# Decoder layer on eight cores: the scaled output mix stays in PSUM for the residual addition

### What does this kernel compute?

```python
mix = jnp.concatenate([fox_o, mlstm_o], axis=-1) @ w_out[l]
x = x + gt1 * rmsnorm(mix, g_post_mix[l])

h = rmsnorm(x, g_pre_ffn[l]) * (1.0 + sc2) + sh2
u = causal_dwconv(h @ w_up[l], ffn_conv_w[l], ffn_conv_b[l])
ua, ub = jnp.split(u, 2, axis=-1)
y = (jax.nn.silu(ua) * ub) @ w_down[l]
x = x + gt2 * rmsnorm(y, g_post_ffn[l])
```

### What was edited?

The scaled mix is written back to the PSUM banks that it was read from. The residual addition reads it there and writes the sum to `X1`. The wait for the store of the old `X1` moves behind the mix, and TensorE waits for the addition, not for the mix, before it fills a pair of banks again.

```diff
@@ pe_c @@
                             if t >= 3:
-                                pe.wait_ge(s_xm, t - 2)
+                                pe.wait_ge(s_x1, t - 2)
@@ dve_c @@
                             if t == 0:
                                 dve.wait_ge(s_bc, 64)
+                            mix = PSALL[:, 1024 * (t % 3): 1024 * (t % 3 + 1)]
+                            dve.scalar_tensor_tensor(mix, mix, SS[:, 32 + t: 33 + t], BC[0][:], ALU.mult, ALU.mult).then_inc(s_xm, 1)
                             if t >= 3:
                                 dve.wait_ge(s_xs[t % 3], 16 * (t // 3))
-                            dve.scalar_tensor_tensor(X1[t % 3][:], PSALL[:, 1024 * (t % 3): 1024 * (t % 3 + 1)],
-                                                     SS[:, 32 + t: 33 + t], BC[0][:], ALU.mult, ALU.mult).then_inc(s_xm, 1)
                             dve.wait_ge(s_xm, t + 1)
                             dve.wait_ge(s_xt[t % 4], 16 * (t // 4 + 1))
-                            dve.tensor_tensor(X1[t % 3][:], X1[t % 3][:], XT[t % 4][:], ALU.add).then_inc(s_x1, 1)
+                            dve.tensor_tensor(X1[t % 3][:], mix, XT[t % 4][:], ALU.add).then_inc(s_x1, 1)
@@ pe_u @@
                             if w == 0:
-                                pe.wait_ge(s_xm, 16)
+                                pe.wait_ge(s_x1, 16)
```

### What did one profiled run look like?

How to read it: one execution, slowest core, us unless ns; L and a number is a source line. 1 busy time by engine, 2 the same in 40 slices (tenths; PEclk the granted TensorE clock), 3 DMA queues, 4 the chain that set the end, 5 groups by cost and what they waited for, 6 DMA issues and landing times.

```text
span 1054.0 us, 15846 instructions; the slowest of 8 cores (1047.8 to 1054.0 us)
## 1 busy us (share of the span) xinstructions
PE 923.5 (88%) x5237; PEld 442.9 (42%) x5237; DVE 684.9 (65%) x740; ACT 527.6 (50%) x849; POOL 297.8 (28%) x283
## 2 busy tenths in 40 slices
PE   0669998999689787975886799999999999999997
PEld 0224444554234353443343344444444444444443
DVE  6445637999577586867799477777777777222222
ACT  1135448999565564555688444445445445111111
POOL 5010011210003472473255245554433343100000
PEclk9779999999889898998999799999999999999999
DMA  9984018782504300122776145444322220242331
GB/s 181 186 208 88 2 19 131 110 132 30 1 11 108 53 2 11 31 43 40 238 212 210 30 80 80 80 73 79 60 41 40 40 35 7 90 146 103 120 120 60
DMA packets 40269, 87.75 MB, mean 83 GB/s; under 512 B 7840, under 2 KB 8096, under 8 KB 39936
## 3 DMA queue, kind: packets, MB, share of 16 engines
q0 software_dynamic: 21456, 41.59, 25.4%
q1 hardware_dynamic: 18736, 45.15, 14.2%
HBM read 111.12 MB, written 16.79 MB: 121 GB/s over the span
## 4 chain that ended last, share of the span: by engine, by line
PE 69%; DVE 9%; issue 8%; DMA 6%; ACT 4%; POOL 1%; SPq 1%; another core or an unknown queue 1%; DVEq 0%; ACTq 0%; POOLq 0%
PE ps L1304 29%; PE ps L1380 14%; PE ps L797 5%; PE ps L409 4%; PE ps L424 4%; PE ps L331 3%; DMA sb_wa<-wada 3%; PE ps L809 2%; PE ps L339 2%; DVE sb_BCE L607 2%; DMA sb_OT<-xT 2%; DVE sb_x1C L1245 2%; ACT sb_ptf L488 1%; DVE sb_Ym L1089 1%; PE ps L817 1%
## 5 line engine op out<-in xcount | busy, mean ns | idle before, releaser
L1304 PE MATMUL ps<-sb_BIGA,sb_AR 128*128 128x512 bf16 x1408 | 305.7, 380 | 0.0
L1337 DVE SCALAR_TENSOR_TENSOR sb_AR<-ps,sb_smalls,sb_AR 128x1024 f32<-128x1024 f32 (+2 forms) x176 | 225.7, 1283 | 87.6 <-ACT sb_AR L1313 77.4
L1304 PEld LDWEIGHTS ps<-sb_BIGA,sb_AR 128*128 128x128 bf16 x1408 | 138.2, 98 | 167.1 <-issue 2.1
L1313 ACT ACTIVATE sb_AR<-ps,sb_smalls 128x1024 f32<-128x1024 f32 x88 | 106.0, 1204 | 158.8 <-PE ps L1304 158.8
L1380 PE MATMUL ps<-sb_wd,sb_G 128*128 128x512 bf16 x704 | 152.1, 379 | 0.0
L488 ACT ACTIVATE sb_ptf<-ps 128x512 bf16<-128x512 f32 (+1 forms) x288 | 136.4, 738 | 16.5 <-PE ps L409 9.8
L607 DVE RECIPROCAL sb_BCE<-ps 64x512 f32<-64x512 f32 x32 | 107.4, 3355 | 32.4 <-DMA sb_KZ<-sb_BCE 17.8
L1291 POOL TENSOR_TENSOR sb_G<-sb_AR 128x2048 bf16<-128x2048 f32 x22 | 99.7, 4532 | 71.8 <-DVE sb_AR L1337 71.8
L409 PE MATMUL ps<-sb_AR,sb_KZ 128*128 128x512 bf16 (+1 forms) x320 | 109.8, 355 | 9.3 <-ACT sb_ptf L488 8.1
L424 PE MATMUL ps<-sb_ptf,sb_VA 128*128 128x512 bf16 (+1 forms) x320 | 108.5, 356 | 3.4 <-DVE sb_OT L609 2.6
L1380 PEld LDWEIGHTS ps<-sb_wd,sb_G 128*128 128x128 bf16 x704 | 68.9, 98 | 83.1
(11 more groups left out here) (169 smaller groups left out, 1124.1 us busy)
## 6 DMA issues: line engine op xcount, KB each, us to landing
sb_AR<-wup POOLq DMA_DIRECT2D x44, 256.0 KB, 3.8
sb_wa<-wada POOLq DMA_DIRECT2D x36, 256.0 KB, 4.9
sb_OT<-xT SPq DMA_DIRECT2D x4, 2048.0 KB, 17.9
sb_xtC<-x SPq DMA_DIRECT2D x16, 512.0 KB, 5.5
x1s<-sb_x1C SPq DMA_DIRECT2D x16, 512.0 KB, 5.7
sb_BIGA<-x1s SPq DMA_DIRECT2D x16, 512.0 KB, 4.3
out<-sb_BIGA SPq DMA_DIRECT2D x16, 512.0 KB, 2.9
sb_FW<-wfm POOLq DMA_DIRECT2D x24, 256.0 KB, 6.3
```

Source lines behind the costliest of these rows:

```text
L1304: ii = pe.matmul(PS[4 * (w % 2) + blk], W[w % 4][:, kc * 128:(kc + 1) * 128], hblk(kc, blk), start=(kc == 0), stop=(kc == 7))
L1313: act.activation(ACC[w % 3][:, hf * 1024:(hf + 1) * 1024], PSALL[:, o + hf * 1024: o + (hf + 1) * 1024], AF.Identity, bias=smalls[:, C_FCB ...
L1337: dve.scalar_tensor_tensor(ACC[w % 3][:, lo:hi], PSALL[:, o + lo - sh: o + hi - sh], smalls[:, C_FCW + ch * 3 + tap: C_FCW + ch * 3 + tap ...
```

### What were the times without the change?

| | us |
|---|---|
| median of 3 runs (1059.52 to 1062.76) | 1060.59 |
| the profiled execution, its own time | 1055.56 |
| its span, slowest core (cores 1047.8 to 1054.0) | 1054.0 |
| TensorE busy | 923.5 |
| VectorE busy | 684.9 |
| ScalarE busy | 527.6 |
| GpSimd busy | 297.8 |
| stage of the output projection, first matmul to the first of the up-projection | 498.9 to 589.0 |

### What did the forecast say?

VectorE was taken to bound the output projection, then ScalarE at 4.43 us a tile. Savings of 4.4 us from tiles, 1.0 from the last addition and 0.7 from lag make 6.1 us: 1054.5 us predicted, between 1051 and 1058.5.

### Did it help?

Run time went down by 0.65%.

The changed kernel takes 1052.99 us (median); the kernel before, measured beside it, 1059.62 us. The ratio is 0.9935, 95% interval 0.9925 to 0.9944: faster by 0.65%, 6.9 us. The ratio is taken over the fast runs alone, so it differs a little from the quotient of the two medians, which stand 6.6 us apart. The profiled execution took 1051.92 us (cores 1044.7 to 1050.4 us); its slowest core is core 7, that of before was core 1.

What follows compares the result with a forecast made beforehand.

Steps and rivals of the forecast that it cites:

- VectorE sets the pace before: Output projection, kernel before: VectorE's three passes follow each other with only a 0.17 us wait, 4.84 us a tile.
- A PSUM source escapes the hold: VectorE's scaled mix, with PSUM and SBUF inputs, takes 1.27 us although GpSimd starts inside it; the changed addition should match.
- Afterwards ScalarE is the limit, at 4.43 us a tile: Output projection after the change: VectorE's period falls to some 3.8 us, so ScalarE's own work, 4.84 - 0.41 us, limits.
- The sum, 6.1 us: Predicted saving in the output projection: 4.4 us over about 11 tiles, 1.0 us last addition, 0.7 us VectorE's lag.
- VectorE's lag behind ScalarE at the end: End of the output projection: VectorE's delay behind ScalarE, by estimate 0.7 us, would be gone.
- The later return of the banks costs nothing: TensorE fills three pairs of PSUM banks, and an addition ends well over a period before its pair is wanted: no cost.
- The other side: VectorE's mix reading and writing one PSUM bank takes 2.5 us, a tile about 5.1 us, time 1064 us; slower given 0.06.
- TensorE's own need: Output projection: TensorE waited 0.78 us in each 4.84 us period, so it was said to need 4.06 us a tile.

### Why was the prediction right?

The main cause, shown: in the kernel before, VectorE's residual addition read two SBUF tensors and was held by GpSimd's shift addition; with the mix left in PSUM it is not. The addition fell from 2.27 to 1.22 us, the tiles of the stage from 4.84 us to mostly 4.32, the stage from 89.9 to 83.0 us, and the kernel from 1059.62 to 1052.99 us. With the changed order kept and only that operand put back in SBUF, the addition was 2.27 us, a tile 4.84 us, and the ratio to the kernel before 0.9986 (0.9953 to 1.0019). With the kernel before kept and GpSimd's addition replaced by a fill that reads nothing, the addition with two SBUF inputs took 1.22 us in all 16 tiles and the stage 80.2 us.

The Trainium skill's page "SBUF — State Buffer" (Who interferes with whom) states that a VectorE instruction with two SBUF inputs contends with a GpSimd instruction that reads SBUF, and not with one that only writes. The runs agree on both: held additions took 2.27 us, and an addition that began inside a GpSimd fill took 1.22 us. The rule that the prediction took from the same section of the Trainium skill, that a VectorE instruction with at most one SBUF input does not contend, is stated there for instructions outside VectorE's two-port modes; no run here tests that condition.

- *VectorE sets the pace before.* Right. More closely, it was a ring of two engines: GpSimd's pass (2.35 us), the addition that ends 1.08 us after it, the normalising pass (1.27 us, begun 0.08 us before the end shown for the addition), and 0.22 us until GpSimd starts again; that is 4.84 us, the full time of a tile. The mix ended 1.4 us before GpSimd's pass did, so its length did not count.
- *A PSUM source escapes the hold.* Right, but the row it was read from could not show it: that mix began 0.29 us before GpSimd's pass. In the changed kernel the addition begins 1.7 us after the start of GpSimd's pass, while it still runs, and takes 1.22 us.
- *Afterwards ScalarE is the limit, at 4.43 us a tile.* The engine was right, the size a little off. ScalarE runs without a wait for another engine from tile to tile, and VectorE waits 0.44 us for it; with half of its second square left out, two tiles in three followed at 3.9 us. A tile takes 4.32 us: the prediction took off only the wait of 0.41 us, but when no wait stands there the next ScalarE instruction also starts about 0.1 us before the end shown for the one in front (copy 549.25 to 550.26, square from 550.16).
- *The sum, 6.1 us: 4.4 from ScalarE's shorter tiles, 1.0 from the last addition, 0.7 from VectorE's lag behind ScalarE at the end.* From the two traces: over the 11 tiles between the first square of tile 4 and that of tile 15, 53.23 us before and 48.07 us after, so 5.16 us (the mean after is 4.37 us, since two tiles took 4.59); tile 4 came 0.14 us later, counted from the first matmul; the mix of the last tile follows its square by 1.89 us and not 2.62, 0.73 us; its addition is 1.04 us shorter. Together 6.8 us, against the 6.9 us of the stage; so the term of the tiles was 0.8 us too small, and the other two fit. The forecast of 1054.5 us started from 1060.59 us; measured beside the changed kernel, the kernel before took 1059.62 us.
- *The later return of the banks costs nothing.* Right. In the changed kernel TensorE waits, from tile 4 on, only for GpSimd, and with the late return and the addition held as before the stage was the old one, 89.3 to 90.0 us. The margin was not "well over a period", though: the addition of tile 10 ended at 554.74 us and the matmuls of tile 13, which need its banks, began at 559.20 us, 4.5 us later with tiles of 4.32 us.
- *The other side: read and write of the same PSUM bank might slow the mix to 2.5 us.* It did not: 1.29 us, against 1.27 into SBUF.
- *The next limit.* TensorE's own need, read as 4.06 us, was not the next floor, and was read too high, since single tiles followed at 3.9 us. With ScalarE's second square halved, the stage went from 83.0 only to 82.0 us, where about 80 us had been expected. A loop from TensorE through ScalarE, VectorE and GpSimd back to TensorE closed every three tiles in 12.75 us, 4.25 us a tile, and late in the stage the additions of seven cores waited for stores of `X1`, 0.4 to 2.7 us in all; the core that had no such wait still took 81.4 us. Here the need of each single engine did not give the floor, since each works through its program in a fixed order. The prediction did not look for this loop; that it lay 0.07 us a tile below ScalarE's 4.32 us, and did not take from the gain, was luck.

### What carries over to other kernels?

When a VectorE pass over two SBUF tensors is far longer than the same pass elsewhere, lay GpSimd's passes beside it: if it ends a constant time after GpSimd's (here 1.08 us), it is probably held. Here one operand left in PSUM, where it already was, freed it at no cost in length. Price the gain by the next engine's need, its own wait taken off, and not by what the freed pass loses: here 1.05 us a tile came off the addition, and about 0.5 us off the tile. Before shortening the next engine, look for a loop across tiles and for a store that holds a buffer: here the two left 1.0 us of an expected 3.

### What did the runs show of the hardware?

- The held time is shown as busy, within the length of the held instruction (2.27 us in place of 1.22), not as idle time before it. A share of busy time therefore hides it; the mean of one instruction, compared with unheld ones of the same shape, shows it.
- A VectorE pass of 128x1024 float32 from PSUM back into the same PSUM banks took 1.29 us, against 1.27 us into SBUF, and an addition with one operand from PSUM 1224 ns, as with both in SBUF and GpSimd not reading.
